# Another order of issue for two stages of a hybrid decoder layer: router tiles started one after another, attention generators started with offsets

## The diff under test

`_interleave` gets start offsets, used for attention with 0, 2 and 4 turns for the three generators of a group. The router stage no longer runs in groups of three: a new function starts the next tile when at least 10 turns have passed since the last start and fewer than 3 tiles are live. Nothing in the tiles' and blocks' own steps, buffers or shapes is changed.

```diff
-    P2A_IL = 3
-    for t0 in range(0, NT_OWN, P2A_IL):
-        _interleave([tile(t) for t in range(t0, min(t0 + P2A_IL, NT_OWN))])
+    _rolling([(lambda t=t: tile(t)) for t in range(NT_OWN)], 3, 10)
...
-            _interleave([attn(h, qb, i) for i, qb in enumerate(grp)])
+            _interleave([attn(h, qb, i) for i, qb in enumerate(grp)], offsets=[0, 2, 4])
...
-def _interleave(gens, weights=None):
+def _interleave(gens, weights=None, offsets=None):
     gens = list(gens)
     weights = list(weights) if weights is not None else [1] * len(gens)
-    live = list(zip(gens, weights))
+    offsets = list(offsets) if offsets is not None else [0] * len(gens)
+    live = list(zip(gens, weights, offsets))
+    rnd = 0
     while live:
         nxt = []
-        for g, wgt in live:
+        for g, wgt, off in live:
             alive = True
-            for _ in range(wgt):
-                try:
-                    next(g)
-                except StopIteration:
-                    alive = False
-                    break
+            if rnd >= off:
+                for _ in range(wgt):
+                    try:
+                        next(g)
+                    except StopIteration:
+                        alive = False
+                        break
             if alive:
-                nxt.append((g, wgt))
+                nxt.append((g, wgt, off))
         live = nxt
+        rnd += 1
+
+
+def _rolling(thunks, width, skew):
+    thunks = list(thunks)
+    live = []
+    rnd = 0
+    last_start = -skew
+    while thunks or live:
+        if thunks and len(live) < width and rnd - last_start >= skew:
+            live.append(thunks.pop(0)())
+            last_start = rnd
+        nxt = []
+        for g in live:
+            try:
+                next(g)
+                nxt.append(g)
+            except StopIteration:
+                pass
+        live = nxt
+        rnd += 1
```

## The computation

```python
# MoBA: 4 heads, 16 blocks of 256 keys; a query sees its own block and its 3 best earlier blocks
gate = einsum('bhqd,bhnd->bhqn', q, mean_of_block(k))       # earlier blocks only
sel = top_k(gate, 3)
p = softmax(concat([s_sel, s_own]))                         # scores of chosen blocks, own block causal
y_mb = p_sel @ v_sel + p_own @ v_own
...
mix = concat([y_dn, y_mb]) @ w_out
h = layer_norm(ALPHA * x + mix, ln1_g, ln1_b)
p_group = softmax(h @ router_w1 + router_b1)                # top 1 of 4 groups
logits2 = (h @ router_w2 + router_b2) of the chosen group   # top 2 of its 4 experts
gates = top2 weights, spread over the 16 experts
y = sum over e of gates[:, e] * ((silu(h @ w_gate[e]) * (h @ w_up[e])) @ w_down[e])
out = layer_norm(ALPHA * h + y, ln2_g, ln2_b)
```

## The kernel as it stood

| | |
|---|---|
| time, median of 2 runs | 4278.56 us (4243.64 and 4313.48) |
| the profiled execution's own time | 4247.57 us |
| its span | 4246.0 us |
| mean granted TensorE clock over the span, eight cores | 0.72 to 0.726 |
| PE / DVE / ACT / POOL busy | 65% / 47% / 30% / 18% |
| MoBA stage (180 to 1142 us): PE / DVE / ACT busy | 631.83 / 493.95 / 342.99 us of 962, clock 0.77 |
| router stage (2925 to 3292 us), of it 3050 to 3110 us: PE / DVE / ACT / POOL busy | 26.58 / 18.67 / 9.64 / 17.73 us of 60, clock 0.64 |

### One profiled run, no edit

The page is one execution under the profiler, slowest core; times in us unless marked ns, Lnnn a source line. Parts: engine busy times, 40 slices in busy tenths (PEclk is TensorE's granted clock), DMA queues, the critical chain, the costliest instruction groups (busy, mean ns, idle before and its releaser), DMA issues. The chain is left out here.

```text
span 4246.0 us, 49981 instructions; the slowest of 8 cores (4226.1 to 4246.0 us)
## 1 busy us (share of the span) xinstructions
PE 2768.6 (65%) x17512; PEld 1689.7 (40%) x17512; DVE 2002.7 (47%) x5939; ACT 1291.3 (30%) x3272; POOL 745.6 (18%) x1070
## 2 busy tenths in 40 slices
PE   1666666666566765677667755773544688888875
PEld 0343333433333433344234423441333455555543
DVE  1453654536555555555555555552322244444445
ACT  0242332424354444444444444441111000000012
POOL 2303002030012211322122212222132000000024
PEclk9878678787765557555655565555656899999998
DMA  7101001000000000000000000002000311111101
GB/s 104 45 1 40 9 6 43 1 30 1 15 1 1 1 11 1 1 1 11 0 1 1 5 6 1 1 1 61 23 22 5 70 30 30 31 30 30 30 26 55
DMA packets 38041, 82.87 MB, mean 20 GB/s; under 512 B 3472, under 2 KB 17296, under 8 KB 37792
## 3 DMA queue, kind: packets, MB, share of 16 engines
q0 software_dynamic: 21072, 43.24, 6.4%
q1 hardware_dynamic: 16720, 36.44, 2.6%
HBM read 114.51 MB, written 8.39 MB: 29 GB/s over the span
## 5 line engine op out<-in xcount | busy, mean ns | idle before, releaser
L775 ACT ACTIVATE PT<-bank 128x512 bf16<-128x512 f32 x544 | 299.5, 596 | 463.0 <-PE bank L762 462.8
L428 PE MATMUL bank<-wd,he 128*128 128x512 bf16 x1024 | 254.5, 393 | 180.4 <-DVE he L418 180.4
L762 PE MATMUL bank<-mv,PT 128*128 128x129 bf16 x2176 | 251.5, 257 | 145.3 <-ACT PT L775 94.8
L791 DVE SCALAR_TENSOR_TENSOR Oacc<-bank,msel,Oacc 128x129 f32<-128x129 f32 x840 | 260.5, 347 | 180.0 <-PE bank L762 164.0
L411 ACT ACTIVATE sg<-bank 128x512 f32<-128x512 f32 x128 | 76.4, 597 | 767.0 <-PE bank L399 760.6
L413 DVE TENSOR_TENSOR t<-bank,sg 128x512 f32<-128x512 f32 x128 | 88.5, 692 | 463.1 <-PE bank L404 463.1
L762 PEld LDWEIGHTS bank<-mv,PT 128*128 128x128 bf16 x2176 | 158.7, 111 | 271.9 <-DVE Oacc L791 138.9
L399 PE MATMUL bank<-hT,wg 128*128 128x256 bf16 x2048 | 247.5, 275 | 27.3 <-DMA wd<-w_d 27.3
L404 PE MATMUL bank<-hT,wu 128*128 128x256 bf16 x2048 | 245.0, 273 | 0.0
L762 PE MATMUL bank<-xT_sb,wdn 128*128 128x512 bf16 x768 | 233.6, 477 | 13.9 <-DMA wdn<-w_dn 13.9
L762 PE MATMUL bank<-mqT,mkT 128*128 128x256 bf16 x1088 | 241.6, 342 | 0.0
(11 more groups left out here) (193 smaller groups left out, 5305.3 us busy)
## 6 DMA issues: line engine op xcount, KB each, us to landing
cos<-c_cos SPq DMA_DIRECT2D x32, 256.0 KB, 2.8
sin<-c_sin SPq DMA_DIRECT2D x32, 256.0 KB, 3.2
xT_sb<-xT POOLq DMA_DIRECT2D x8, 1024.0 KB, 44.5
xt<-x_own SPq DMA_DIRECT2D x16, 512.0 KB, 3.9
wg<-w_g POOLq DMA_DIRECT2D x8, 1024.0 KB, 9.9
wu<-w_u POOLq DMA_DIRECT2D x8, 1024.0 KB, 15.8
wd<-w_d POOLq DMA_DIRECT2D x8, 1024.0 KB, 20.0
out<-ysb SPq DMA_DIRECT2D x16, 512.0 KB, 2.7
```

The costliest lines, as they stand in the source:

```text
L428: S.add('pe', lambda e, yb=yb, HE=HE, tl=tl, half=half, p=p, el=el, jc=jc, first=first, last=last: e.matmul(banks[yb][:], lhsT=HE[:, tl * ...
L762: return S.add('pe', lambda e: e.matmul(out, lhsT=lhsT, rhs=rhs, start=start, stop=stop), reads=reads, writes=writes)
L775: return S.add('act', lambda e: e.activation(out=out, in_=in_, func=func, scale=scale, **kw), reads=reads, writes=writes)
L791: return S.add('dve', lambda e: e.scalar_tensor_tensor(out=out, in0=in0, scalar=scalar, in1=in1, op0=op0, op1=op1), reads=reads, writes=wr ...
```

## On the chip

New time over old: 1.0526, so slower.

The changed kernel takes 4462.97 us in the median (11 runs), the kernel before 4247.64 us (10 runs); the ratio is 1.0526, 95% interval [1.0494, 1.0558]. It is slower by about 220 us. The intervals and ratios here leave out executions in which one die of the chip was disturbed, while the medians count all.

What follows compares the result with a forecast made beforehand. Waits in in-order engines' lists were taken to bound both stages. Attention at about +120 us and the router stage at -87 gave +33 on the undisturbed 4244 us; the prediction was 4275 us, range 4200 to 4345.

Steps and rivals of the forecast that it cites:

- both stages are bound by waits in in-order lists and add up: Attention and router stage: waits in in-order engines' lists bound both, not one busy engine; barriers put both on the critical path.
- The router stage: Router stage: rolled, one tile's projection covers another's GpSimd steps; 367 us falls to 280, 16 us per tile, -87 us.
- the 11.4 us per tile of TensorE's own work: Router stage: if rolled tiles reach this, about 205 us (-160); with attention losing as computed, the kernel takes 4204 us.
- The order on TensorE with two generators live: Attention pairs: each product stands right behind its own scores, nothing covers the exponential; 1.88 us becomes 2.62, +89 us.
- The price of the clock: Attention: a block costs 1.31 us, a pair 2.62 us, plus about 15 us where the clock is low.
- The price of the order: Attention: exposed exponentials cost +0.74 us per pair turn, +89 us, and +18 us with three generators live.
- term for three generators: Attention with three live: the same reasoning as for pairs gives an estimated +0.3 us for 60 turns, +18 us.
- The sign and the range: Whole kernel: 4275 us, range 4200 to 4345; chances 0.07 faster by over 2%, 0.72 within, 0.21 slower.
- The forecast's own worst case: Attention at the low clock throughout, pairs at +1.2 us: the kernel would take about 4335 us.

## Looking back

### Why the prediction was right in its signs and wrong in its size

The measured outcome, 4463 us against 4248, has one main cause: with attention generators started two steps apart, TensorE's granted clock falls to its lower level, 1.2 GHz, on top of a worse order. Where two generators are live, each value product (the matmul with the values) stands directly behind its own scores in TensorE's in-order list, so TensorE idles for the length of an exponential at every key block, and everything it does between takes longer. A turn of two key blocks went from 1.88 to 3.60 us. When matmuls that compute nothing needed were put into this idle time of the changed kernel, the clock in a head's attention rose from 0.51 to 0.96, the turn fell to 2.78 us and the kernel took 4233.56 us.

Point by point:

- That both stages are bound by waits in in-order lists and add up: right. DeltaNet (1758 us) and the experts (956 us) did not change, and with the router tiles rolled and attention left as it was the profiled execution took 4155.47 us, 92 us less than before.
- The router stage, forecast at -87 us with 16 us per tile: right. Its tiles fell from 368 to 277 us (17.3 each, start and end of the row of tiles included), and the whole stage by 93 us. TensorE's busy time in it stayed at 176 to 182 us and GpSimd's wait for a tile's VectorE work fell from 285.8 to 189.9 us, so the gain is idle time that closed. The stage did not reach the 11.4 us per tile of TensorE's own work.
- The order on TensorE with two generators live, scores 1, product 1, scores 2, product 2, with no cover for the exponential: right. TensorE's idle time before the products, released by ScalarE's exponential, rose from 23.4 to 87.7 us a head. With generators started one step apart, which keeps scores, scores, product, product where two are live, the kernel took 4181.68 us.
- The price of the clock: this is the step that failed. The forecast priced a key block at 1.31 us, from rows of the kernel before at nearly the full clock (0.98), the pair at 2.62 us, and added "about 15 more where the clock is low". Where two and three generators are live, the intervals between exponentials added up to 500.3 us before, 796.2 after and 626.2 with TensorE's idle time filled. So the fall of the clock cost some 796.2 - 626.2 = 170 us, more than ten times the 15.
- The price of the order: near. It comes to some 626.2 - 500.3 = 126 us, and the forecast had 107 for it (89 with two live, 18 with three). The split between order and clock is rough. The added matmuls lengthen a block a little (1.39 us against 1.31), which puts too much on the order, and the clock with them was above that of the kernel before (0.88 and 0.94 against 0.82), which puts too much on the clock. That the forecast's 107 came out near is in part luck, since its term for three generators was too small.
- The term for three generators, +0.3 us a turn. Measured from the sums, it is 3 x (334.0 - 221.2)/220 = 1.5 us on average, and 3 x (276.9 - 221.2)/220 = 0.8 us with the idle time filled, so the clock explains about half. One turn in the fourth head took 2.37 us before, at a granted clock of 1.00 (1100.67 to 1103.04 us), and 4.09 after, at 0.50 (1398.48 to 1402.57 us). The forecast applied the reasoning for two to three, and it does not hold there: only one product of three stands directly behind its own scores, and the +0.3 was not worked out from a row.
- The sign and the range: slower was right, but as the small difference of two terms (+120 and -87), and slower by over 2% had a chance of 0.21. The 4463 us lie 118 above the upper end of 4345. The forecast's own worst case, "attention at the low clock throughout with pairs at +1.2 us", named the right state and under-priced it. The kernel before already had blocks with one generator live at the low clock (granted clock 0.50 from 205.30 to 211 us) each 207.10 - 205.30 = 1.80 us, which makes a serial pair 3.60 us, +1.72 us and not +1.2:

```profile
202.93 0.60 ACT L775 ACTIVATE PT<-bank 128x512 bf16<-128x512 f32 x1 [1.08 <-PE bank L762]
...
205.30 0.63 PE L762 MATMUL bank<-mqT,mkT 128*128 128x256 bf16 x2
205.97 0.60 ACT L775 ACTIVATE PT<-bank 128x512 bf16<-128x512 f32 x1 [1.14 <-PE bank L762]
206.71 0.59 PE L762 MATMUL bank<-mv,PT 128*128 128x129 bf16 x4 [0.78 <-ACT PT L775]
207.10 0.63 PE L762 MATMUL bank<-mqT,mkT 128*128 128x256 bf16 x2
```

These rows, with the block at the full clock (scores at 202.51, product at 203.58, next scores at 203.82 us), also show where the clock's 0.49 us a block lie. The exponential takes 0.60 us in both. From the scores' start to the exponential it is 0.42 us at the full clock and 0.67 at the low one, from the exponential's end to the product 0.05 and 0.14, and from the product to the next scores 0.24 and 0.39.

Of attention's 313 us, 299 lie inside the four heads' key blocks (992.4 against 693.0 us). The other 14 lie between them, in the projections of the next head, where the clock was 0.74 after two of the heads in place of 0.82 and 0.85.

Why could the clock have been foreseen? In the kernel before, the clock was 0.82 with two or three generators live and 0.54 with one. One live generator is the case in which each product stands directly behind its own scores. The change makes the turns of two look like that case, so its clock, and not only its order, should have been taken from those rows. The Trainium skill, page "TensorE: Matmul & The Clock Gate", section "Part 1: The HAM clock gate (the "warmup" mystery)", says that the throttled state is the default and that activity releases the throttle; by that, filling the idle time should raise the clock, and the trace agrees (0.51 to 0.96).

What stays open: why the clock falls with three generators live, where most products have other matmuls in front of them. With starts one step apart no product stands directly behind its own scores, and such a turn still took 3.59 us at a clock of 0.50 (before: 2.37 us at 1.00). No run added matmuls to that order.

### What to carry to other kernels

When a change alters the order of issue of an in-order engine, write that engine's list out for each number of live streams and look at what stands between a producer and its consumer. A distance between streams has to be judged for each number of them: a distance of one kept a pair's turn at 1.88 us and cost 42 us with three live. Price the new pattern with rows that have both its order and its clock: if the stretch that looks like the new pattern runs at the lower TensorE clock today, the whole stage probably will, and the busy share will not show it (65% before and after). A rolling start of long tiles whose phases use different engines paid here without any change to the tiles.

### What the hardware showed that was not expected

- TensorE lost its clock without any long pause: idle for 0.7 to 0.8 us in front of most products, and busy for 149.20 us of 253, it ran a head's whole attention at a mean granted clock of 0.51, and before the change at 0.74. With three generators live the pauses can be half as long: with starts one step apart the longest in a turn was 0.35 us, and the clock was 0.50. The profile's busy share did not tell the two apart, 11.39 us of 14 against 8.40 of 10 in lockstep, while the number of matmuls did, 73 in 14 us against 76 in 10 (1117 to 1131 us, clock 0.50; 1096 to 1106 us, clock 0.87).
- Matmuls whose result nobody reads made the kernel faster: ten of 127 columns before each exposed product took 229 us off the changed kernel.
- In the rolled router stage small VectorE instructions took as long as the GpSimd instruction beside them. Before, an operation on 128x16 elements took 175 ns (all 16 of them 174 to 176), and after, 2.32 us in the median of 16. Timeline after, with a GpSimd multiplication that began 0.03 us earlier:

```profile
3341.50 2.34 POOL L292 TENSOR_TENSOR rr<-rr,g 128x1024 f32<-128x1024 f32 x1 [10.91 <-DVE sm L314]
3341.53 2.34 DVE L316 TENSOR_TENSOR sm<-sm 128x16 f32<-128x16 f32 x1
3343.91 0.17 DVE L320 TENSOR_REDUCE sm<-sm 128x1 f32<-128x16 f32 x1
3343.92 2.35 POOL L294 TENSOR_TENSOR rr<-rr,b 128x1024 f32<-128x1024 f32 x1
...
3345.00 0.69 DVE L244 BATCH_NORM_STATS2 st<-rr 128x6 f32<-128x512 f32 x1
```

  VectorE's busy time in the stage rose from 108.33 to 153.17 us with the same 304 instructions, 45 us of waiting that is booked as work. The Trainium skill, page "GPSIMD Engine Reference", section "1. Specifications", says that GpSimd shares its SBUF interfaces with VectorE, with contention for VectorE instructions with two SBUF inputs or in a two-port mode; the trace agrees (2.34 us against 0.175 for the same instruction), and shows in addition that this one ends within 0.03 us of GpSimd's (3343.87 and 3343.84 us). The statistics at 3345.00 us, with one input, kept their 0.69 us beside the next GpSimd instruction. How much this costs the stage was not tried.
